# One mixer layer on eight cores: the order of the gate and value projections beside the linear attention

## The diff under test

The first six main items of the stage are now values tiles, then three rounds of two tiles of `G 0` and two tiles of values follow, and then `G 1` as before. The side items and their places in the list stay as they were. The two weight jobs change places, so that the values' weights come ahead of those of `G 0`. By the turn of the three weight buffers `mod 4` is now loaded when the last values tile is done and `mod 5` when the last tile of `G 0` is; before it was the other way round. The loads of cached keys and values hang on the item `dv 11`, which is now the ninth main item and was the thirteenth.

```diff
-    main = [[("G", 0, T)] for T in range(6)] + [[("dv", T)] for T in (8, 0, 9, 1, 10, 2, 11, 3, 4, 5, 6, 7)]
+    main = [[("dv", T)] for T in (8, 0, 9, 1, 10, 2)]
+    for p_, rest in enumerate(((11, 3), (4, 5), (6, 7))):
+        main += [[("G", 0, 2 * p_)], [("G", 0, 2 * p_ + 1)]] + [[("dv", T)] for T in rest]
     main += [[("G", 1, T)] for T in range(6)]
...
-        WJOBS = [("win", 512), ("win", 1056), ("win", 1568), ("win", 2592), ("win", 2080), ("win", 3104), ("mod", 4), ("mod", 5)]
+        WJOBS = [("win", 512), ("win", 1056), ("win", 1568), ("win", 2080), ("win", 2592), ("win", 3104), ("mod", 4), ("mod", 5)]
...
-        WLAST = [last("gv"), last("dq"), last("dp"), last("G", 0), last("dv"), last("G", 1), last("mr"), last("mr")]
+        WLAST = [last("gv"), last("dq"), last("dp"), last("dv"), last("G", 0), last("G", 1), last("mr"), last("mr")]
```

## The computation

```python
h = rmsnorm(xp, norm_gain[l]) * (1.0 + sc) + sh
gq, gk, gv, g_f, g_b, dq, dk, dv, gate = project(h, w_in[l], w_gla_alpha[l], b_gla_alpha[l])
o_gla, s_f, s_b = gla_bidirectional(gq, gk, gv, g_f, g_b, zero_state, zero_state)
o_diff = diff_attention(dq, dk, dv, lam)
xp = xp + gt * merge_heads(o_gla, o_diff, gate, gla_head_gain[l], diff_head_gain[l], lam_init, w_out[l])
# the same for the latent tokens, with cached context keys and values, states and rotary
def merge_heads(o_gla, o_diff, gate, ...):
    og = rmsnorm(o_gla, gla_gain)
    od = rmsnorm(o_diff, diff_gain) * (1.0 - lam_init)
    o = jnp.concatenate([og, od], axis=-1) * jax.nn.silu(gate)
    return jnp.einsum('blm,md->bld', o, w_out_l)
```

## The kernel as it stood

| | us |
|---|---|
| median of 3 runs | 315.31 |
| lowest and highest | 314.64, 316.05 |
| profiled execution, time | 318.25 |
| profiled execution, span of the slowest core (core 5) | 317.2 |
| spans of the 8 cores in it | 310.7 to 317.2 |
| TensorE matmul busy | 229.6 (72%) |
| VectorE busy | 166.6 (53%) |
| ScalarE busy | 134.5 (42%) |
| GpSimd busy | 90.2 (28%) |

### Profiler output for the unedited kernel

The page is one execution under the profiler, slowest core; times in us unless marked ns, Lnnn a source line. Parts: engine busy times, 40 slices in busy tenths (PEclk is TensorE's granted clock), DMA queues, the critical chain, the costliest instruction groups (busy, mean ns, idle before and its releaser), DMA issues.

```text
span 317.2 us, 5045 instructions; the slowest of 8 cores (310.7 to 317.2 us)
## 1 busy us (share of the span) xinstructions
PE 229.6 (72%) x1629; PEld 116.7 (37%) x1629; DVE 166.6 (53%) x295; ACT 134.5 (42%) x223; POOL 90.2 (28%) x115
## 2 busy tenths in 40 slices
PE   0033118639998999997987899989898688689820
PEld 0012114306445454543443445345444434354400
DVE  0015051364458233745689687485881616756563
ACT  1123020562555145544671353726646805952411
POOL 8400022000000102433367732813750311430312
PEclk9999999956999999998997999999998959959995
DMA  5999999999940094800290095767809903401403
GB/s 81 211 212 163 138 153 233 158 239 250 192 67 0 0 121 55 124 35 35 23 171 7 35 109 158 81 88 205 129 0 122 143 3 91 176 3 66 177 23 133
DMA packets 26526, 35.00 MB, mean 110 GB/s; under 512 B 4671, under 2 KB 20994, under 8 KB 26500
## 3 DMA queue, kind: packets, MB, share of 16 engines
q0 software_dynamic: 20832, 21.52, 47.2%
q1 hardware_dynamic: 5668, 13.15, 13.0%
HBM read 46.22 MB, written 5.77 MB: 164 GB/s over the span
## 4 chain that ended last, share of the span: by engine, by line
PE 44%; DMA 19%; DVE 14%; issue 8%; ACT 7%; POOL 6%; another core or an unknown queue 1%; DVEq 0%; ACTq 0%; POOLq 0%
PE psb L520 43%; DMA arena<-wlr 13%; DMA arena<-wout 6%; DVE arena L981 3%; PE psb L768 1%; DVE arena L1254 1%; POOL arena L1281 1%; DVE arena L1136 1%; POOL arena L1338 1%; DVE arena L1249 1%; POOL arena L1328 1%; ACT arena L808 1%; POOL arena L1315 1%; ACT arena L886 1%
## 5 line engine op out<-in xcount | busy, mean ns | idle before, releaser
L520 PE MATMUL psb<-arena 128*128 128x512 bf16 (+8 forms) x1373 | 212.3, 311 | 70.6 <-ACT arena L808 23.8
L520 PEld LDWEIGHTS psb<-arena 128*128 128x128 bf16 (+3 forms) x1373 | 101.0, 102 | 175.5 <-issue 108.0
L950 ACT ACTIVATE arena<-psb 128x1024 bf16<-128x1024 f32 x32 | 32.4, 1032 | 19.2 <-PE psb L520 19.1
L768 PE MATMUL psb<-arena 128*128 128x129 bf16 x256 | 21.9, 234 | 4.6 <-ACT arena L950 2.7
L1272 POOL DMA_DIRECT2D arena<-win x6 | 5.4, 914 | 67.3 <-PE psb L520 67.3
L1308 POOL TENSOR_TENSOR arena<-arena 128x512 bf16<-128x512 f32 (+1 forms) x12 | 13.7, 1157 | 26.4 <-DVE arena L1091 26.4
L981 DVE TENSOR_TENSOR arena<-arena 128x512 f32<-128x512 f32 x24 | 14.7, 685 | 11.7 <-ACT arena L817 11.7
L768 PEld LDWEIGHTS psb<-arena 128*128 128x128 bf16 x256 | 16.2, 103 | 12.2 <-issue 12.2
L1328 POOL TENSOR_TENSOR arena<-arena 128x512 f32<-128x512 f32 x12 | 16.1, 1348 | 14.2 <-DVE arena L1110 14.2
L824 ACT ACTIVATE arena<-arena 128x512 bf16<-128x512 f32 x15 | 10.9, 801 | 17.0 <-DVE arena L995 15.6
L975 DVE TENSOR_TENSOR arena<-arena 128x1024 bf16<-128x1024 f32 x3 | 3.7, 1218 | 25.7 <-DMA arena<-xT 25.7
(11 more groups left out here) (108 smaller groups left out, 229.1 us busy)
## 6 DMA issues: line engine op xcount, KB each, us to landing
arena<-win POOLq DMA_DIRECT2D x7, 1024.0 KB, 40.4
arena<-wmod POOLq DMA_DIRECT2D x6, 1024.0 KB, 20.8
arena<-xT POOLq DMA_DIRECT2D x4, 1024.0 KB, 39.6
arena<-xtm SPq DMA_DIRECT2D x6, 512.0 KB, 3.7
arena<-xT SPq DMA_DIRECT2D x2, 1024.0 KB, 15.4
arena<-wout POOLq DMA_DIRECT2D x2, 1024.0 KB, 15.7
yp<-arena SPq DMA_DIRECT2D x4, 512.0 KB, 2.7
ndk<-arena SPq DMA_DIRECT2D x4, 256.0 KB, 2.9
```

Source lines behind the costliest of these rows:

```text
L520: return nc.tensor.matmul(out, lhsT=lhsT, rhs=rhs, start=start, stop=stop)
L768: ins = nc.tensor.matmul(psb(it, qb)[:, m * 129:(m + 1) * 129], lhsT=es_[:, m, i * 256 + qb * 128:i * 256 + (qb + 1) * 128], rhs=vap, star ...
L950: a.activation(out=E[n % 4], in_=psb2(it), func=AF.Exp, scale=SCALE_ATT).then_inc(EV[it][0], 1)
```

## On the chip

Run time went up by 1.5%.

The kernel became slower: 320.99 us median (319.45 to 321.84, 4 runs) against 315.68 us before (314.64 to 316.45, 4 runs); the ratio is 1.0151, with a 95% interval of 1.0104 to 1.0199. The forecast was 311.5 us.

A forecast was written before the change was run, and what follows sets the result against it. The prediction took the elementwise engines to set the pace at the stage's start, with TensorE waiting for GpSimd's first `ktil`. Terms 3.6 + 1.2 - 0.5 - 0.5 = 3.8 us, off 315.3, gave 311.5 us, range 307.5 to 315.8.

The forecast's parts named there:

- The first `ktil` comes earlier, so TensorE's wait of 3.6 us goes and is a gain: Stage front: without gate tiles and clearing ahead on GpSimd, `ktil` comes about 4 us earlier, gaining 3.6 us.
- 1.2 us of lost clock come back: Stage front, 166 to 174 us: of 1.7 us lost to TensorE's lowered clock, 1.2 us return.
- VectorE has room behind the sixth tile; 0.5 us for new short waits of the gates there: Middle of stage: VectorE, busy 2.48 of 4 us, absorbs the moved gate work; new short waits cost 0.5 us.
- `mod 4` nearly fits, 0.5 us lost; if it doesn't, 320.6 us: Later `mod 4` load costs 0.5 us; otherwise TensorE waits 9.1 us, giving 320.6 us; chance of slower overall 0.13.
- The load of `wout` starts earlier: End of the gates: the last gate tile ends earlier, so `wout`'s load on the chain starts earlier; no separate size.

## Review

### Why the prediction was wrong

The main cause: the change put work in front of the linear attention's chain in the in-order queues of GpSimd and VectorE, in the middle of the stage. The kernel took 320.99 us instead of 315.68. On the median core the stage went from 78.63 to 85.06 us (+6.4), in two halves. (The kernel moved by 5.3 us: the time behind the stage fell from 79.4 to 77.7 us on the median core, and why is not shown.) Moving the issue of the cached keys' and values' loads back to its old place in the list alone brought the stage to 81.73 us and the kernel from a ratio of 1.0151 to one of 1.0074. So 3.3 us are the loads, whose issue holds GpSimd for 5.4 us ahead of a head norm that VectorE (4.2 us), and then TensorE (4.6 us on six cores, 3.0 on two), waits for. The 3.1 us that remain are the new order itself, and nearly all of them are clock: with the issue moved back, idle time was 8.5 us (8.3 before), but in the middle TensorE's clock fell to its lower level on all eight cores (on one of them after TensorE had been busy for 2.64 of 4 us) and cost 3.4 us on six of them and 1.7 us on two. With VectorE's multiply of the six gate tiles left out as well, so that nothing of them stood in its queue, no core showed that fall, and the stage took 76.8 us, without that work. Which of TensorE's short waits the fall hangs on stays open.

- *The first `ktil` comes earlier, so TensorE's wait of 3.6 us goes and is a gain.* This step failed first. The wait went, but the next link ended at the same time: VectorE's first mask multiply began at 169.30 instead of 169.68 us, because VectorE waits for ScalarE's exponentials and then builds the carried state. The order before, with only the clearing taken out of `ktil`'s way, showed it alone: the wait on GpSimd shrank from 3.4 to 1.3 us, one of 2.3 us on VectorE came up, idle time stayed at 8.5 us, and the kernel stayed at a ratio of 1.0027 (0.9986 to 1.0067). That VectorE was busy for 3.65 of 4 us in the same stretch was in the prediction's rows, but its sum took GpSimd alone for the limit.
- *1.2 us of lost clock come back.* The fall at the front stayed (1.7 us on the median core before and after), when two waits of 1.7 us for VectorE replaced the one of 3.6 us. It can come back: in the old order with only the clearing moved it did so in full on five of eight cores, but the stage became only 0.8 us shorter there, and the three others lost more than before.
- *VectorE has room behind the sixth tile; 0.5 us for new short waits of the gates there.* Mis-sized: 3.1 us. With the loads' issue moved back, VectorE was busy for 3.83 of 4 us where the clock fell. The waits are short (1.2 and 1.4 us), but the clock falls behind them. A values tile's bank is freed by ScalarE's copy; a gate tile's waits for its turn in VectorE's queue, behind products of other tiles. Cutting the gate's multiply from 512 to 8 columns left that wait at 1.2 us and halved the fall on most cores (1.7 us on six, 3.4 us on two); taking the tile out of the queue removed both. That the wait for the bank makes the clock fall is not shown: on two cores of the changed kernel it fell where that wait was 0.4 us.
- *`mod 4` nearly fits, 0.5 us lost; if it doesn't, 320.6 us.* The time came out near 320.6 us, but not by this way: TensorE had no wait for either `mod` load.
- *The load of `wout` starts earlier.* On the slowest core it was issued at 241.49 instead of 235.32 us, because the stage ended later. Only that core of the eight waited for it before (2.7 us).
- What was missing altogether is the issue of the loads of the cached keys and values, which hang on one values tile (`dv 11`). The diff moved them from the thirteenth to the ninth main item, ahead of two `ktil` and a head norm in GpSimd's queue, and no term of the sum had them. Holding GpSimd for 5.7 us at that place in the old order, with no transfer added or moved, gave VectorE the same wait (4.15 against 4.23 us) and the kernel a ratio of 1.0087 (1.0044 to 1.0129): a blocked queue is enough for that wait, without any traffic.

What the runs leave open is why single cores show further or longer falls of the clock at other places of the stage (two cores of eight before, two after, three with the clearing moved). In that last run two cores with nearly the same busy time of TensorE at the front (2.16 and 3.06 us of two stretches of 4 us, against 2.10 and 3.04) differed: one kept a clock of 1.00, the other fell to 0.53.

### What to carry to other kernels

A wait that a change removes is worth only the distance to the next link that ends there, so look at what the waiting engine needs second-last; here it was VectorE's chain, which began only 0.4 us earlier once `ktil` was out of its way. When an item moves in a shared order, follow everything that hangs on it into every in-order queue, the issue of loads included (0.5 to 0.8 us of GpSimd for each of eight here). And count short waits together with the clock: behind two of them, of 1.2 and 1.4 us, most cores here lost another 3.4 us of clock.

### What was not expected of the hardware

Issuing a load takes GpSimd's own time: 0.54 to 0.77 us for each of the eight loads of 128 KB, 5.4 us in a row in which nothing else of its queue runs but four small clearings of 0.12 to 0.15 us. The Trainium skill says, in "Perfetto Trace Analysis", section "What 'DMA-bound' means", that such slices in the issuing engine's row are descriptor generation and not the movement of data; the trace agrees, since the data landed a median of 4.4 us (keys) and 6.3 us (values) after the issue, long after these slices had ended.

Two multiplies of VectorE that read both inputs from SBUF (L1173 and L1174) took 1.15 and 1.75 us after the change, where they took 0.69 and 0.68 us before; GpSimd was multiplying a gate tile at that time, in 1.71 us instead of 1.27. The Trainium skill states in "SBUF — State Buffer", section "Who interferes with whom", that a VectorE instruction with two SBUF inputs contends with a GpSimd instruction that reads SBUF, and these rows agree; a gate tile in the middle of the chain thus cost VectorE more than its own multiply here.
